# Layer 0 of a fused two-block transformer: the compression network first and on raw fp32 weights in four column groups, with projection chunks, output units and the compressed branch set between the head pairs

## The chip, the cores and the metric

The kernel runs on one core of a Trainium2 chip. The metric is device time in microseconds of the whole program; a lower one is better. PE is TensorE (matmuls; its weight loads are listed apart), DVE VectorE, ACT ScalarE, POOL GpSimd, SP SyncE, which issues the weight DMAs.

## The reference

Two blocks of two layers each work on 256 tokens of width 1024. Only the attention of the very first layer is touched:

```python
h = rms_norm(x, attn_norm[0]); z = h @ w_in_e[0]         # 1024 -> 2072 columns
# z: 8 query heads aq | kc vc ks vs kw vw (2 kv heads each) | gates | 8 query heads bq | bk bv
kc = silu(blocks(akc + pe_k) @ wk1) @ wk2                # "compression network": 15 blocks of 32
vc = silu(blocks(avc + pe_v) @ wv1) @ wv2                # tokens, 2048 -> 256 -> 64, for k and for v
a_out = g0 * softmax(aq kc^T) vc                         # compressed branch
      + g1 * softmax(rope(aq) rope(ks)^T) vs             # selected branch (all blocks at 256 tokens)
      + g2 * softmax(rope(aq) rope(kw)^T) vw             # window branch
b_out = softmax_with_sink(rope(bq) rope(bk)^T, band 128) bv
x = x + concat(a_out, b_out) @ w_out_e[0]                # then the feed-forward, and three more layers
```

## The kernel before

All weights come from HBM as fp32 in "units" of up to 128x1024 elements, in the order of the list `UNITS`. SP loads unit n into slot n mod 8 of `w_raw` once unit n-8 has been used. ACT then rounds each unit to fp32r (`w_hi`, L618) and DVE subtracts (`w_lo`, L1025); together these are called the split of a unit. PE multiplies with three matmuls per tile, lo\*hi, hi\*hi and hi\*lo (`product`, L1731 to L1733). `AHEAD` = 4 is the number of units by which the splits run ahead of their use. A matmul on plain fp32 operands stands in the trace as two records.

A "chunk" is a block of output columns of a projection, collected in two PSUM banks (one for each 128 tokens) and then copied out by ACT and DVE, which is called taking it. `w_in_e` has five chunks: 0 to 2 of 512 columns, 3 and 4 of 268, each of four units. The activation transposes that attention needs (`prep0`, eleven "fills" of a PSUM bank, each four PE transposes) are copied into `reg` by ACT and DVE in turn.

Layer 0 runs in this order: norm, chunks 0 and 1, transposes 0 to 3, chunk 2, transposes 4 to 6, chunk 3, transpose 7, chunk 4; then the compression network's first matrices (`cmp_k_w1` and `cmp_v_w1`, four units each, L1731 with 32 columns of `bt_hi`/`bt_lo` stationary and 256 columns of weights streaming); transposes 8 to 10; the rest of the network (L2050, L2055, L2060), the compressed scores (L2071) and their softmax; then the attention of 24 "instances" (16 of selected and window heads, 8 sink heads), and then the output projection `w_out_e`, two chunks of four units.

The attention is a software pipeline over steps s (`attention` on PE, ACT and DVE), one instance a step. For an instance PE makes scores (L1927, for two instances at once), DVE adds the mask and finds the row maximum (L1167), ACT does the exponential (L733, L735), DVE forms the factor and scales the probabilities (L1257 to L1265), PE transposes them (L1968, 3 transposes), ACT copies the even ones and DVE the odd ones (L1191), PE multiplies with v (L1953, two instances at once) into a bank of a head pair, and ACT and DVE (L1284) write the hi and lo half of the pair's output. Meanwhile PE's queue holds nothing but attention. All engines run their queues strictly in the written order, and semaphores join them.

The attention of the second layer (`attn1`, `heads_1`) is written in another way: a list `HEADS_1` sets a common order for the three engines, in which units of the projections stand between head pairs.

## Time before, and its profile

| | |
|---|---|
| runs | 998.20, 994.24, 1003.98 us; median 998.2 us |
| span of the profiled execution | 996.8 us (its own time is not listed apart; the median lies 1.4 us above its span) |
| PE / PE weight load busy | 913.4 / 774.3 us (92% / 78%) |
| DVE / ACT / POOL busy | 655.8 / 493.0 / 81.1 us (66% / 49% / 8%) |
| mean granted clock of TensorE | 0.973 of full speed |

Times of rows are microseconds from the start of the span. A row's busy time of PE includes the drain of the last matmul; what a matmul costs in a stream is the distance from start to start.

### The profile page before, as it was taken

How to read it: one execution, taken by the hardware profiler on the slowest of the kernel's cores; microseconds unless marked ns; L12 is line 12 of the kernel's file. 1: busy time of each engine (PE TensorE's matmuls, PEld its weight loads, DVE VectorE, ACT ScalarE, POOL GpSimd, SP SyncE). 2: the span in 40 equal slices, each digit the busy share in tenths (PEclk: the TensorE clock that was granted, in tenths of full speed). 3: DMA queues.
4: the chain of work that ended last, by engine and by line, in shares of the span. 5: the costliest groups of instructions: out<-in, count | busy, mean ns of one | idle time of the engine just before them, and what ended most of it. 6: DMA issues, size and time to landing. Idle time of an engine off the chain costs nothing. (4 is left out here: it accounts for less than half of the span.)

```text
span 996.8 us, 14710 instructions
## 1 busy us (share of the span) xinstructions
PE 913.4 (92%) x5572; PEld 774.3 (78%) x5572; DVE 655.8 (66%) x1221; ACT 493.0 (49%) x902; POOL 81.1 (8%) x87
## 2 busy tenths in 40 slices
PE   4897779999999999999999999998988789889887
PEld 3785447899998878776799999886887468668755
DVE  4778994655555458876755556447876947787454
ACT  5444662545454335476554555334544635455651
POOL 2000000000000000000000000004643000220010
PEclk9998979999999999999999999999998999999799
DMA  9464003566656647523656656657752026533101
GB/s 332 141 204 168 1 1 113 163 190 191 192 189 210 189 152 216 174 94 107 177 171 189 200 173 212 190 154 199 242 177 95 1 69 201 169 106 118 52 1 43
DMA packets 96790, 148.69 MB, mean 149 GB/s; under 512 B 6272, under 2 KB 59680, under 8 KB 96592
## 3 DMA queue, kind: packets, MB, share of 16 engines
q1 hardware_dynamic: 94512, 140.50, 44.8%
q10 hardware_dynamic: 1296, 4.83, 1.5%
q0 software_dynamic: 912, 2.41, 0.9%
q8 instruction: 45, 0.74, 0.3%
q14 instruction: 25, 0.20, 0.1%
HBM read 146.67 MB, written 1.05 MB: 148 GB/s over the span
## 5 line engine op out<-in xcount | busy, mean ns | idle before, releaser
L1025 DVE TENSOR_TENSOR w_lo<-w_raw,w_hi 128x1024 fp32r<-128x1024 f32 (+2 forms) x269 | 319.9, 1211 | 139.3 <-ACT w_hi L618 135.7
L618 ACT ACTIVATE w_hi<-w_raw 128x1024 fp32r<-128x1024 f32 (+2 forms) x269 | 274.4, 1042 | 152.6 <-DMA w_raw<-in_w_gate_up 61.4
L1731 PE MATMUL ps<-hT_hi,w_lo 128*128 128x256 f32 x704 | 199.6, 284 | 2.5 <-DVE w_lo L1025 1.9
L1732 PE MATMUL ps<-hT_hi,w_hi 128*128 128x256 f32 x704 | 199.2, 283 | 0.0
L1733 PE MATMUL ps<-hT_lo,w_hi 128*128 128x256 f32 x704 | 199.2, 283 | 0.0
L1731 PE MATMUL ps<-w_hi,hT_lo 128*128 128x512 f32 (+3 forms) x448 | 174.2, 389 | 11.1 <-DVE w_lo L1025 4.4
L1733 PE MATMUL ps<-w_lo,hT_hi 128*128 128x512 f32 (+3 forms) x448 | 170.4, 380 | 0.0
L1732 PE MATMUL ps<-w_hi,hT_hi 128*128 128x512 f32 (+3 forms) x448 | 170.1, 380 | 0.0
L1731 PEld LDWEIGHTS ps<-hT_hi,w_lo 128*128 128x128 f32 x704 | 135.1, 192 | 3.2 <-ACT z L687 2.1
L1732 PEld LDWEIGHTS ps<-hT_hi,w_hi 128*128 128x128 f32 x704 | 135.1, 192 | 0.0
L1733 PEld LDWEIGHTS ps<-hT_lo,w_hi 128*128 128x128 f32 x704 | 135.1, 192 | 0.0
L1731 PEld LDWEIGHTS ps<-w_hi,hT_lo 128*128 128x128 f32 x448 | 85.0, 190 | 31.0 <-issue 6.4
L1733 PEld LDWEIGHTS ps<-w_lo,hT_hi 128*128 128x128 f32 x448 | 84.8, 189 | 15.7
L1732 PEld LDWEIGHTS ps<-w_hi,hT_hi 128*128 128x128 f32 x448 | 85.2, 190 | 14.2
L1731 PE MATMUL ps<-w_hi,hid_lo 128*128 128x512 f32 x176 | 69.5, 395 | 0.0
L1733 PE MATMUL ps<-w_lo,hid_hi 128*128 128x512 f32 x176 | 69.4, 395 | 0.0
L1732 PE MATMUL ps<-w_hi,hid_hi 128*128 128x512 f32 x176 | 69.4, 395 | 0.0
L1968 PE MATMUL ps<-table,prob 128*128 128x128 f32 x248 | 44.7, 311 | 23.8 <-DVE prob L1265 22.3
L1968 PEld LDWEIGHTS ps<-table,prob 128*128 128x128 f32 x248 | 29.6, 154 | 44.2 <-DVE prob L1265 34.3
L1927 PE MATMUL ps<-reg 64*128 64x256 f32 (+2 forms) x288 | 48.3, 430 | 4.9 <-DVE reg L1074 1.7
L530 POOL TENSOR_TENSOR small<-small 128x1 f32<-128x1 f32 x10 | 5.6, 556 | 528.6 <-DVE small L1032 528.6
L672 ACT ACTIVATE z<-ps 128x512 f32<-128x512 f32 (+3 forms) x20 | 11.2, 561 | 70.1 <-PE ps L1733 70.1
(239 smaller groups left out, 1189.6 us busy)
## 6 DMA issues: line engine op xcount, KB each, us to landing
w_raw<-in_w_gate_up SPq DMA_DIRECT2D x176, 256.0 KB, 4.4
w_raw<-in_w_down SPq DMA_DIRECT2D x44, 512.0 KB, 4.2
w_raw<-in_w_in_e SPq DMA_DIRECT2D x38, 512.0 KB, 4.7
w_raw<-in_w_qkv_o SPq DMA_DIRECT2D x24, 512.0 KB, 4.3
w_raw<-in_w_in_o SPq DMA_DIRECT2D x20, 512.0 KB, 3.7
w_raw<-in_w_out_e SPq DMA_DIRECT2D x16, 512.0 KB, 4.9
w_raw<-in_w_out_o SPq DMA_DIRECT2D x16, 512.0 KB, 3.5
w_raw<-in_w_in_e SPq DMA_DIRECT2D x8, 268.0 KB, 2.7
```

The lines of the kernel that those rows point to most:

```text
L530: g.tensor_tensor(rstd[:, t:t + 1], ms[:, t:t + 1], halfs[:, 0:1], ALU.pow)\
L618: n.activation(w_hi[:, u % RING, 0:size], w_raw[:, u % RING, 0:size], ACT.Copy).then_inc(hi_ready, 1)
L672: n.activation(dst[0][:, 0, lo:lo + w], ps[:, BANK[d], 0:w], ACT.Copy).then_inc(acc_free[0], 1)
L1025: v.tensor_tensor(w_lo[:, u % RING, 0:size], w_raw[:, u % RING, 0:size], w_hi[:, u % RING, 0:size].bitcast(F32), ALU.subtract).then_inc(lo ...
L1731: m.matmul(o, lhs[1], rhs[0], start=start, stop=False)
L1732: m.matmul(o, lhs[0], rhs[0], start=False, stop=False)
L1733: return m.matmul(o, lhs[0], rhs[1], start=False, stop=stop)
L1927: ins = m.matmul(o, it["q"][:, t * P:(t + 1) * P], it["k"][:, 0:w], start=True, stop=True)
L1968: ins = m.transpose(ps[:, TB + f % 2, col:col + P], prob[:, i % 4, 256 * t + kt * P:256 * t + kt * P + P], ident)
```

## The change

The network's weights come before chunks 3 and 4 in the stream, k and v units alternating, and are no longer split. Its first matrices are multiplied by plain fp32 matmuls on `w_raw`, each with 32 columns of `bt` (fp32, now in `z`) stationary. Four such matmuls, for k and v and for even and odd rows, write the partition groups 0, 32, 64 and 96 of one PSUM bank. The halves are folded together by a matmul with a small table `fold`, which also transposes, and silu is applied after it.

A list `HEADS_0` sets the order of all three engines from there on, with entries for a piece of the network ("M"), scores ("S"), scaling ("SC"), transposes ("T"), v ("PV"), units of chunks 3 and 4 ("unit"), units of `w_out_e` ("out"), the compressed branch ("HT", "KV", "CS", "CSOFT", "CT", "CMP"), rope of the sink heads ("ROPE") and the output halves ("MIX"). Factors are formed for two instances at once, and ACT alone copies the transposed probabilities. The compressed branch is added to a pair's bank after its other two, not before. `cmp` transposes 4 to 6 move into the middle of chunk 2.

```diff
-    projection("w_in_e")
-    chunk("cmp_k_w1", 0, 16, 256)
-    chunk("cmp_v_w1", 0, 16, 256)
+    projection("w_in_e", (0, 1, 2))
+    for k in range(0, 16, 4):
+        out.append(("cmp_k_w1", 0, k, 4, 256))
+        out.append(("cmp_v_w1", 0, k, 4, 256))
+    projection("w_in_e", (3, 4))
...
+HEADS_0 = [("M", 0), ("M", 1), ("prep", 7), ("S", 0), ("M", 2), ("M", 3), ("H1",),
+           ("S", 1), ("SC", 0), ("unit", 3, 0), ("T", 0), ("HT",), ("unit", 3, 1),
+           ("S", 2), ("SC", 1), ("PV", 0), ("unit", 3, 2), ("T", 1), ("KV",), ("unit", 3, 3), ("take", 3),
+           ("S", 3), ("SC", 2), ("PV", 1), ("unit", 4, 0), ("T", 2), ("CS",), ("unit", 4, 1),
+           ("S", 4), ("SC", 3), ("PV", 2), ("unit", 4, 2), ("T", 3), ("CSOFT",), ("unit", 4, 3), ("take", 4),
+           ("S", 5), ("SC", 4), ("CT",), ("PV", 3), ("CMP", 0), ("T", 4), ("CMP", 1), ("MIX", 0),
+           ("S", 6), ("SC", 5), ("ROPE", 0), ("PV", 4), ("T", 5), ("MIX", 1),
+           ("S", 7), ("SC", 6), ("ROPE", 1), ("PV", 5), ("CMP", 2), ("T", 6), ("MIX", 2),
+           ("prep", 8), ("prep", 9), ("prep", 10), ("SC", 7),
+           ("S", 8), ("PV", 6), ("T", 7), ("out", 0), ("S", 9), ("SC", 8), ("PV", 7), ("CMP", 3), ("T", 8), ("MIX", 3),
+           ("S", 10), ("SC", 9), ("PV", 8), ("T", 9), ("MIX", 4), ("out", 1),
+           ("S", 11), ("SC", 10), ("PV", 9), ("T", 10), ("MIX", 5),
+           ("SC", 11), ("PV", 10), ("T", 11), ("MIX", 6), ("out", 2), ("PV", 11), ("MIX", 7)]
...
+            two = [FIRST[name, 0] + 2 * k for name in WHOLE]
...
+            for l in range(0, 4, 2):
+                for s in range(2):
+                    for odd in range(2):
+                        g = 32 * (2 * s + odd)
+                        ins = m.matmul(ps[g:g + 32, H1, 0:256], bt[:, s, 4 * k + l + odd, :], raw[s][:, l + odd, :],
+                                       start=k == 0 and l == 0, stop=k == 3 and l == 2)
+            ins.then_inc(units_used, 2)
...
-            for n in range({"attn1": 3, "attn3": 4}.get(stage, 0), 4):
+            for n in range({"attn0": 3, "attn1": 3, "attn3": 4}.get(stage, 0), 4):
```

PE's queue from the end of the network's first matrices to the first probability transposes, before. `tmp` is the hidden layer, `w_58` the second matrices, `reg` the transposed activations, `extra` the compressed probabilities.

```order
L1710 MATMUL ps<-table,extra 128x128 [waits t_drained_even]
...
L2050 MATMUL ps<-table,tmp 128x32 [waits h1,acc_free_1,acc_free_0]
...
L2055 MATMUL ps<-small,w_58 128x30 [waits small_in,h1k]
...
L2060 MATMUL ps<-w_58,hA 128x64 [waits h1v]
...
L2071 MATMUL ps<-small,reg 128x15 [waits kc_sb,t_drained_odd,t_drained_even]
...
L1927 MATMUL ps<-reg 128x128 x2
...
L2082 MATMUL ps<-table,extra 128x128 [waits t_drained_odd,pcmp]
...
L1927 MATMUL ps<-reg 128x128 [waits max_ready]
...
L1968 MATMUL ps<-table,prob 128x128 [waits t_drained_even,probs_ready]
```

The same queue now, from the first piece of the network to the transposes of head pair 0:

```order
L2179 MATMUL ps<-w_raw,z 32x256 [waits slot_full_4,acc_free_1,slot_full_5,acc_free_0,blocks]
L2179 MATMUL ps<-w_raw,z 32x256 x7
L2179 MATMUL ps<-w_raw,z 32x256 [waits slot_full_6,acc_free_1,slot_full_7,acc_free_0,blocks]
...
L1850 MATMUL ps<-table,extra 128x128 [waits t_drained_odd,kw_ready]
...
L2067 MATMUL ps<-reg 128x128 [waits t_drained_even,t_drained_odd,acc_free_1,acc_free_0]
...
L2179 MATMUL ps<-w_raw,z 32x256 [waits slot_full_0,acc_free_1,slot_full_1,acc_free_0,blocks]
...
L2179 MATMUL ps<-w_raw,z 32x256 [waits slot_full_2,acc_free_1,slot_full_3,acc_free_0,blocks]
...
L2067 MATMUL ps<-reg 128x128 [waits max_ready,t_drained_odd,t_drained_even]
...
L2104 MATMUL ps<-table,prob 128x128 [waits t_drained_even,probs_ready]
...
L2189 MATMUL ps<-table,tmp 128x64 [waits t_drained_even,h1]
```

The first scores have moved ahead of everything that depends on the network, and between the last score row shown and the transposes a unit of chunk 3 stands.

DVE's queue for two instances of the selected branch before (the mask rows, which come as pairs, are left out):

```order
L1257 RECIPROCAL fac<-den 128x2
L1260 TENSOR_TENSOR fac<-fac,small 128x2
L1264 TENSOR_SCALAR prob<-prob,fac 128x128
L1265 TENSOR_SCALAR prob<-prob,fac 128x256
L1191 COPY probT<-ps 128x384
L1025 TENSOR_TENSOR w_lo<-w_raw,w_hi 128x1024
```

and now, for head pair 3, with a piece of the compressed softmax and a split behind it:

```order
L1446 RECIPROCAL fac<-den 128x4
L1449 TENSOR_TENSOR fac<-fac,small 128x4
L1452 TENSOR_SCALAR prob<-prob,fac 128x128
L1453 TENSOR_SCALAR prob<-prob,fac 128x256
...
L1105 TENSOR_TENSOR w_lo<-w_raw,w_hi 128x1024
L1490 TENSOR_REDUCE small<-small 128x16
L1491 TENSOR_SCALAR small<-small 128x16
L1492 RECIPROCAL small<-small 128x16
```

The factor is one chain for both instances, the copy of `probT` has left DVE, and work that stood ahead of the attention stands inside it.

## Rows read from the trace of the kernel before

**Rows 1.** Busy time by engine in stretches: core, busy us (instructions), clock, DMA share, GB/s.

```profile
core 0: us, PE busy (x) PEld busy (x) DVE busy (x) ACT busy (x) POOL busy (x), PEclk, DMA share, GB/s
56.84:95.47 38.63, 31.45 (x268) 29.12 (x266) 34.16 (x72) 20.64 (x27) 0.00 (x0) 0.93 0.68 223
95.47:152.70 57.23, 42.94 (x268) 25.75 (x268) 52.66 (x236) 34.80 (x127) 0.00 (x0) 0.81 0.00 1
...
125.00:150.00 25.00, 18.69 (x106) 10.91 (x108) 23.68 (x111) 15.87 (x60) 0.00 (x0) 0.74 0.00 1
...
417.35:468.10 50.75, 47.06 (x293) 34.77 (x293) 38.44 (x134) 34.18 (x101) 0.00 (x0) 1.00 0.32 102
```

**Rows 2.** Timeline of PE, layer 0: start, busy us, instruction, idle before it.

```profile
56.84 0.37 PE L1731 MATMUL ps<-w_hi,hT_lo 128*128 128x268 f32 x1
...
62.93 0.60 PE L1710 MATMUL ps<-table,extra 128*128 128x128 f32 x4
...
70.64 0.28 PE L1731 MATMUL ps<-w_hi,bt_lo 128*32 128x256 f32 x1
...
81.42 0.28 PE L1733 MATMUL ps<-w_lo,bt_hi 128*32 128x256 f32 x1
...
84.66 1.09 PE L1710 MATMUL ps<-table,z 128*128 128x128 f32 x8 [2.96 <-DVEq L1328]
...
88.94 2.57 PE L2071 MATMUL ps<-small,reg 64*128 64x15 f32 x32
...
174.14 1.32 PE L1721 MATMUL ps<-table,hA 128*128 128x128 f32 x8
```

**Rows 3.** Waits from 56.84 to 152.70: total us, times, longest.

```profile
PE ps L1968 <- DVE prob L1265: 13.5, 13, 2.0
ACT prob L733 <- DVE negm L1167: 13.5, 10, 2.4
```

**Rows 4.** Timeline of DVE, one split and one attention instance of layer 0.

```profile
110.55 1.22 DVE L1025 TENSOR_TENSOR w_lo<-w_raw,w_hi 128x1024 fp32r<-128x1024 f32 x1
111.68 0.28 DVE L1167 CUSTOM_DVE_ANT_0 prob<-ps,table 128x128 f32<-128x128 f32 x1
...
112.24 0.16 DVE L1257 RECIPROCAL fac<-den 128x2 f32<-128x2 f32 x1
...
112.63 0.29 DVE L1264 TENSOR_SCALAR prob<-prob,fac 128x128 f32<-128x128 f32 x1
...
113.09 0.42 DVE L1284 TENSOR_TENSOR hT_lo<-ps,hT_hi 128x256 fp32r<-128x256 f32 x1
```

**Rows 5.** Timeline of DVE, ahead of the attention: small splits, network input, rope, gates.

```profile
44.99 2.59 DVE L1025 TENSOR_TENSOR w_lo<-w_raw,w_hi 128x536 fp32r<-128x536 f32 x4
...
60.22 4.60 DVE L1317 TENSOR_TENSOR tmp<-reg,pe_sb 64x240 f32<-64x240 f32 x8
...
78.84 0.68 DVE L1117 TENSOR_TENSOR tmp<-z,table 128x512 f32<-128x512 f32 x1
...
82.68 0.29 DVE L1117 TENSOR_TENSOR tmp<-z,table 128x128 f32<-128x128 f32 x1
...
84.70 0.17 DVE L1330 TENSOR_SCALAR small<-gains 128x8 f32<-128x8 f32 x1
```

**Rows 6.** Timeline of PE in the interleaved attention of `attn1`: one step.

```profile
443.71 0.87 PE L1953 MATMUL ps<-probT,z 128*64 128x256 f32 x8
444.51 0.93 PE L1927 MATMUL ps<-reg 64*128 64x128 f32 x8
445.37 0.87 PE L1968 MATMUL ps<-table,prob 128*128 128x128 f32 x6
446.00 0.48 PE L1731 MATMUL ps<-w_hi,hT_lo 128*128 128x512 f32 x1
...
448.95 0.87 PE L1953 MATMUL ps<-probT,z 128*64 128x256 f32 x8
```

**Rows 7.** Timeline of PE: an fp32 matmul on the whole array; scores at the lower clock.

```profile
110.61 0.60 PE L1941 MATMUL ps<-extra,hA 128*128 128x256 f32 x2
...
127.98 1.65 PE L1927 MATMUL ps<-reg 64*128 64x128 f32 x8
```

More of the change, by code:

```diff
@@ L96 @@
     LAST[_u[:2]] = _n + 1
+WHOLE = ("cmp_k_w1", "cmp_v_w1")
+SPLIT, _n = [], 0
+for _u in UNITS:
+    _n += _u[0] not in WHOLE
+    SPLIT.append(_n)
 DENSE, _d = {}, 0
@@ L399, in instances @@
                                     bias=mask_rows(0), v=(z0, vlo + HD * (h // 4), HD), causal=True, half=h % 2,
-                                    pair=h // 2, first=False, last=br == 1, gate=(h, br + 1)))
+                                    pair=h // 2, first=br == 0, last=False, gate=(h, br + 1)))
             for h in range(8):
@@ L1299, in _ @@
         drain("prep0", range(0, 4))
-        chunk("w_in_e", 2, z0)
-        rotate(heads(z0[:, :, 1024:1152]), [kd[:, :, 6:8, 0, :], kd[:, :, 6:8, 1, :]], rope, 2, 32)
-        dve.sem_inc(sem("kw_ready"), 1)
+        split(LAST["w_in_e", 2])
         drain("prep0", range(4, 7))
@@ new lines, in maximum_0 @@
+        def maximum_0(p):
+            i = INST0["attn0"] + 2 * p
+            h = INST["attn0"][2 * p].get("sink")
+            if h is None:
+                maximum("attn0", 2 * p)
+                maximum("attn0", 2 * p + 1)
+                return
+            for j in (2 * p, 2 * p + 1):
+                ins = masked("attn0", j)
+            link(ins)
+            link(v.tensor_tensor(negm[:, i:i + 2, :], negm[:, i:i + 2, :],
+                                 bc(nsink[:, h:h + 2].unsqueeze(2), [P, 2, 2]), ALU.min))
+            dve.sem_inc(max_ready, 2)
+            v.tensor_tensor(esink[:, h:h + 2, :], negm[:, i:i + 2, :],
+                            bc(sinks[:, h:h + 2].unsqueeze(2), [P, 2, 2]), ALU.add).then_inc(sem("sink_shift"), 1)
@@ new lines, in heads_0 @@
+        def heads_0():
+            for what, *at in HEADS_0:
+                if what == "unit":
+                    split(FIRST["w_in_e", at[0]] + at[1] + AHEAD)
+                elif what == "out":
+                    split(FIRST["w_out_e", 0] + at[0] + AHEAD)
+                elif what == "take":
+                    take(DENSE["w_in_e"] + at[0], z0, *COLS["w_in_e"][0][at[0]], LAST["w_in_e", at[0]])
+                elif what == "prep":
+                    drain("prep0", at)
+                elif what == "S":
+                    maximum_0(at[0])
+                elif what == "SC":
+                    scale_0(at[0])
+                elif what == "KV":
+                    compressed_values()
+                elif what == "CS":
+                    compressed_scores()
+                elif what == "CSOFT":
+                    compressed_probs()
+                elif what == "ROPE":
+                    rope_0(at[0])
+                elif what == "MIX":
+                    mix_low("attn0", (4 * at[0] if at[0] < 4 else 2 * at[0] + 8) + (3 if at[0] < 4 else 1))
@@ L2089, in _, with hidden_units @@
-        attention("attn0", compressed)
+        transpose_blocks("prep0", range(6, 7))
+        unit("w_in_e", 2, d + 2, 2)
+        unit("w_in_e", 2, d + 2, 3)
+        def hidden_units(k):
+            pe.wait_ge(sem("blocks"), 1)
+            for t in range(NT):
+                pe.wait_ge(acc_free[t], DENSE["w_in_e"] + 2)
+            two = [FIRST[name, 0] + 2 * k for name in WHOLE]
+            for u in two:
+                pe.wait_ge(slot_full[u % RING], LANDED[u])
+            raw = [w_raw[:, u % RING, :].rearrange("p (l n) -> p l n", l=4) for u in two]
+            for l in range(0, 4, 2):
+                for s in range(2):
+                    for odd in range(2):
+                        g = 32 * (2 * s + odd)
+                        ins = m.matmul(ps[g:g + 32, H1, 0:256], bt[:, s, 4 * k + l + odd, :], raw[s][:, l + odd, :],
+                                       start=k == 0 and l == 0, stop=k == 3 and l == 2)
+            ins.then_inc(units_used, 2)
@@ L2290, in tables @@
         "rope_part": rotation(*turned(pos, 16, 500000.0)),
+        "fold": np.kron(np.eye(2), np.tile(np.eye(32), (2, 1))),
     }
```

435 lines of the change are left out of this document (261 added, 174 removed).

## Prediction

> **What bounds the kernel now.** I read three views: the busy times by engine in stretches, then PE's timeline in layer 0 for its fixed points, then the waits. Most of the program is PE at full clock with hardly a gap; the stretch of this change is not. From the end of the transposes behind chunk 2 (56.84) to the first matmul of the output projection (152.70) 95.86 us pass. In the attention proper, the second of the two stretches, DVE is busy 52.66 of 57.23 us, PE 42.94 at a mean clock of 0.81, and the weight DMAs stand still [rows 1]. PE's transposes wait 13.5 us for the scaled probabilities there, and the exponential on ACT as long for the row maximum [rows 3]: DVE sets the pace, and its queue is full of small operations. In the first stretch PE's dense work is the chunks and then the network (70.64 to 81.42); it waits 2.96 us for the rope of the sink heads and then walks a chain of small steps to the first scaled probabilities [rows 2]. So two resources are used one after the other: first PE with splits, then DVE with a half empty PE. The attention of `attn1`, where units stand between head pairs, is the pattern to compare with: PE is busy 47.06 of 50.75 us, DVE 38.44, clock 1.00 [rows 1].
>
> **The fixed points.** Up to 56.84 both kernels do the same PE work: transposes 4 to 6 only change places with half of chunk 2. Their sources are older than chunk 2's second half, so I cost that at nothing; if they were late, PE would stand for about as long as one fill takes, 0.35 us to the next matmul (62.93, where 0.60 holds the drain). The second fixed point is the norm transpose near the end of the output projection, at 174.14 [rows 2]. The distance is 117.3 us. I work out the new one.
>
> **PE's sum.** In the interleaved step of `attn1` v takes 0.80 us (443.71 to 444.51), scores 0.86, the six transposes 0.63, and a unit of twelve 512-column matmuls 2.95 (446.00 to 448.95) [rows 6]. Three output units: 8.9. A 268-column unit: chunk 3 took 6.1 us for four (56.84 to 62.93), 1.5 each [rows 2]; in a stream a 512-column matmul takes 0.23 (93 of them from 152.70 to 174.14, [rows 2]), twelve 2.77, so changing over to and from attention costs a unit of `attn1` 0.2; I take 1.7; eight of them 13.8. Twelve pairs of scores, transposes and v: 12 x (0.86 + 0.63 + 0.80) = 27.5. Four fills at 0.35: 1.4. Compressed scores 2.4 (88.94, [rows 2]); its 32 records give 0.08 a record for the small matmuls, so the second matrices (12 records) 1.0, the fold 0.3, transposes of the compressed probabilities 0.5. Four whole-array fp32 matmuls of the compressed branch, 0.53 each (0.60 with the drain, [rows 7]): 2.1.
>
> The network's first matrices are the term that the trace doesn't show in its new form: 32 fp32 matmuls of 256 columns on 32 columns of the array. The bounds: one after the other, 32 x 0.53 = 17 us; four at a time, 8 x 0.53 = 4.2 us. What speaks for four at a time is v in [rows 6]: four fp32 matmuls of 256, 256, 128 and 128 columns, into two column groups of 64, take 0.80 us, where one of 256 alone takes 0.53, and so 768 columns one after the other 1.6. Two groups therefore run side by side. I take 4.2; the old form took 10.8 (70.64 to 81.42).
>
> The Trainium skill (TensorEngine Tiling, "Column Tiling" under "When to Use Tiling") gives a fourfold tiling for a stationary operand of 32 columns; by that the term is the same 4.2. The same page ("Key Properties") says that changing the tiling mode drains TensorE, which speaks against pieces between head pairs: each unit would pay for its drain. The 0.2 us that a unit of `attn1` loses agrees with it.
>
> PE's sum is 8.9 + 13.8 + 27.5 + 1.4 + 2.4 + 1.0 + 0.3 + 0.5 + 2.1 + 4.2 = 62.1 us.
>
> **DVE's sum.** One instance before: mask and maximum 0.56 (111.68 to 112.24), factor 0.39, scaling 0.46 (to 113.09); a full split 1.13 (110.55 to 111.68) [rows 4]. A pair now: 2 x 0.56 + 0.39 + 2 x 0.46 = 2.43. The copy of the odd transposes is gone. Twelve pairs 29.2, and the sink links of four some 0.4 each: 30.8. Eight small splits at 0.65 (2.59 for four, [rows 5]): 5.2; six output splits: 6.8. The eight network splits of 1.13 are gone, and so is the halving of the network's input. Rope of the sink heads and its keys 5.9 (78.84 to 84.70), rope of the window keys like the keys there (82.68 to 84.70) 2.0 [rows 5]; The rest is short operations, read off the DVE timeline one by one and put in as estimates: gates 0.9, taking three chunks 1.6, fills 2.0, the compressed branch's copies, scores and softmax 4.5, eight low halves 2.7. Together 62.4 us. Both engines are thus loaded alike, where before DVE alone carried 86.8 us of the stretch and PE 74.4 (sums of [rows 1]).
>
> ACT carried 20.64 + 34.80 = 55.4 us of the old stretch [rows 1]. It loses the network's eight roundings (some 8) and gains twelve copies (some 5) and three output roundings: about as before, 55, still the least loaded of the three. One thing is new in its queue: the silu of the hidden layer stands between exponentials, with a table load before and behind it, so that pair 2's exponentials come later. I allow 2 us for it, within the next item.
>
> **From sums to a length.** Neither sum is the length, since pairs pass PE, DVE, ACT, DVE, PE in turn. I lay it out in three pieces. (a) Ahead of the first unit: DVE takes chunk 2, ropes the window keys, makes the gates and drains transpose 7, 4.3 us; scores, mask, exponentials of two pairs and the first small split follow, about 7 us more, under which the four pieces of the network fit (4.2): 11.4. The network's input (4.60 us of DVE, [rows 5]) is built under the second half of chunk 2; without that cover it would add up to 4.6. (b) Four steps with two units each: DVE 2.43 + splits 1.3 to 2.3 + 1 to 1.7 for the compressed branch; PE 0.86 + 0.63 + 0.80 + 3.5 and up to 2.4. Both are near 5.7: 22.8. (c) Seven steps without small units and the tail: DVE has 31 us there (rope included), PE 31 with the output units. `attn1` took 52.6 us (417.35 to its last v) for PE work of 48.6 by the same prices (ten units, eight pairs, two fills), a factor of 1.08, where only PE was full; with two full engines I take 1.25: 38.8. In all 73.0 us, with PE at 85%.
>
> Then the fourth unit of chunk 0 and chunk 1 up to the norm transpose: 57 matmuls of 0.23: 13.1, and 0.4 for the last output half, an estimate. 73.0 + 0.4 + 13.1 = 86.5 against 117.3: 30.8 us are gained. The profiled span becomes 996.8 - 30.8 = 966.0; by the same difference the median becomes 998.2 - 30.8 = 967.4. I take 967.5. Behind the fixed point nothing is changed, and the weight ring is full again by then, as before.
>
> **Rivals.** (1) *It runs as tightly as `attn1`*: the longer sum, 62.4, times 1.08 = 67 us. Gain 36 or 37, time 962; one that keeps PE full in (a) too could reach 959. For it: the same kind of list does it there. Against: there DVE had 12 us to spare. (2) *The column groups don't run side by side*: the network costs 17 and not 4.2; some 4 of the difference hide under the DVE chain of (a). Cost 9, time 976. For it: four groups appear nowhere in the trace. Against: two do. (3) *The three engines wait for each other in turn*: a pair's chain is closed in each step, and ACT's table loads and the splits standing ahead of exponentials lengthen it. Were each step only as good as before, with PE at 75%, the length is 62.1/0.75 = 83; gain 21, time 977; at 70% 983. (4) *TensorE stays at its lower clock (slower than before)*. In 125 to 150 the mean granted clock was 0.74, and scores took 1.65 us at 1.2 GHz instead of 0.93 at 2.4 GHz [rows 1, 6, 7]. If the small fp32 matmuls and the gaps between the engines' turns kept it at 1.2 GHz through the whole stretch, PE's work would grow by that ratio of 1.77 to 110 us, and the stretch to 123.5: 6 us more than 117.3, time 1004. It decides from a PE length of 103.8 (117.3 less 13.5), at which the whole gain is gone. Against: in `attn1`, with the same mixture, the clock was 1.00 throughout [rows 1].
>
> The Trainium skill (TensorE: Matmul & The Clock Gate, "What's actually happening") calls the slow clock the default, from which activity releases TensorE. That would make rival (4) fade with every unit placed between pairs; the 0.74 of the stretch with the idle PE and the 1.00 of `attn1` agree.
>
> (5) *Nothing of it shows*, since the ends are set elsewhere: PE is followed by PE up to the end, and a PE that comes 31 us earlier to the feed-forward layer finds its weights in the ring. I see no cover for it.
>
> **Chances.** My forecast, 964 to 972: 0.47; rival 1: 0.18; rivals 2 and 3 with times of 972 to 985: 0.28; both at once, up to 995: 0.03; rivals 4 and 5: 0.04. The range that leaves out no more than 2 in 10 is 958 to 980: rival 1 whole, the network serial, or PE at 74%. A measurement of this kernel tells apart about 1%, so faster by over 1% means below 988.2: 0.94; within 1%: 0.04; slower: 0.02.
>
> **What would show it.** In the profile after: M's eight matmuls about 1.1 us a piece (4.3 if serial); the first unit of chunk 3 about 11 us behind the first network matmul; the last v of layer 0 near 130 and the norm transpose near 143; clock near 1.00 but for the steps with rope; splits and DMA going on through the attention; the same durations behind it. Wrong would make it: a clock under 0.8 in the stretch, PE waiting for probabilities in every step by more than 1 us, or an ACT queue in which weights not yet landed hold up the exponentials behind them.

## The result, and the profile of the changed kernel

| | |
|---|---|
| time | 996.2 us (median of 19; 994.5 to 1003.1), before on the same chip 1002.5 us |
| ratio to before | 0.9955, 95% interval 0.9938 to 0.9973 |
| span of the profiled execution | 997.9 us (before 996.8) |
| norm transpose (second fixed point) | 172.49 us (before 174.14 [rows 2], forecast 143.3) |

The change gained 4.5 us, not 31. In this trace 1.65 us of that are seen at the norm transpose; the spans behind it differ from profile to profile by more than the rest (818 to 826 us over all kernels below), so I compare kernels by two numbers: the ratio, and the **distance** from the first network matmul to the norm transpose. Here it is 172.49 - 57.51 = 115.0 us; the forecast in this form is 86.5. A distance comes from one execution, and executions of one kernel differ: the profiled one of the changed kernel took 999.7 us, 3.4 above its median, that of e14 below 978.4 us, 4.0 below its own. So a difference of 2 or 3 us in distance alone shows little.

The busy times by engine (length, then PE, weight load, DVE, ACT, GpSimd, with counts, clock, DMA share, GB/s) in the three pieces of the prediction, ahead of the first unit, steps with units, the rest to the last v, and all of it; the row "57.51:158.80" answers to [rows 1]:

```profile
57.51:71.87 14.36, 7.88 (x85) 4.01 (x85) 8.44 (x34) 6.34 (x22) 0.00 (x0) 0.83 0.66 208
71.87:102.61 30.74, 28.99 (x216) 24.93 (x216) 17.38 (x64) 18.41 (x49) 0.00 (x0) 0.86 0.32 112
102.61:158.80 56.19, 39.76 (x238) 26.87 (x237) 35.67 (x141) 27.56 (x90) 0.00 (x0) 0.85 0.11 34
57.51:158.80 101.29, 76.63 (x538) 55.81 (x537) 61.49 (x238) 52.31 (x159) 0.00 (x0) 0.85 0.25 82
```

DVE's 61.5 us and ACT's 52.3 are what the sums said (62.4 and 55). The length is not: 14.4, 30.7 and 56.2 us against 11.4, 22.8 and 38.8. In the middle piece PE is busy 28.99 of 30.74 us, at a granted clock of 0.86: there the miss is PE's own work, not waiting. In the last piece no engine is busy for more than 40 of 56 us, the mark of engines that take turns. PE's 76.6 us hold the lower clock: 0.85 here.

PE's timeline at the fixed points, the answer to [rows 2]:

```profile
57.51 1.93 PE L2179 MATMUL ps<-w_raw,z 128*32 128x256 f32 x32
63.37 3.48 PE L2179 MATMUL ps<-w_raw,z 128*32 128x256 f32 x32
71.87 0.56 PE L1871 MATMUL ps<-w_hi,hT_lo 128*128 128x268 f32 x1 [4.07 <-issue]
172.49 1.32 PE L1861 MATMUL ps<-table,hA 128*128 128x128 f32 x8
```

The waits between 56 and 160 us (total, times, longest), the answer to [rows 3]:

```profile
ACT prob L833 <- DVE negm L1292: 22.6, 7, 6.0
DVE prob L1292 <- PE ps L2067: 15.9, 7, 5.6
DVE hT_lo L1370 <- ACT hT_hi L802: 12.5, 7, 3.9
...
PE ps L2104 <- DVE prob L1453: 10.3, 6, 3.3
```

This is new. Before, PE waited for DVE and DVE for hardly anybody (52.66 of 57.23 us busy [rows 1]). Now each waits for the other: ACT for DVE's maximum, DVE's masks (L1292) for PE's scores (L2067), DVE's low half (L1370) for ACT's high half (L802), PE's transposes (L2104) for DVE's scaling (L1453).

### The profile page after: what moved, and what is told of

It is laid out like the page before. It is cut to its first block and busy times, and to the rows that moved or that the text cites. A ratio compares the mean times of both kernels' runs of the same rounds, so it can differ in the third digit from the quotient of the medians.

```text
span 997.9 us, 14606 instructions
## 1 busy us (share of the span) xinstructions
PE 908.7 (91%) x5540; PEld 769.5 (77%) x5540; DVE 633.8 (64%) x1157; ACT 488.3 (49%) x904; POOL 80.4 (8%) x87
## 5 line engine op out<-in xcount | busy, mean ns | idle before, releaser
L1105 DVE TENSOR_TENSOR w_lo<-w_raw,w_hi 128x1024 fp32r<-128x1024 f32 (+1 forms) x261 | 310.2, 1211 | 130.0 <-ACT w_hi L651 125.9
L651 ACT ACTIVATE w_hi<-w_raw 128x1024 fp32r<-128x1024 f32 (+1 forms) x261 | 266.2, 1041 | 137.9 <-DMA w_raw<-in_w_gate_up 51.9
L1871 PE MATMUL ps<-w_hi,hT_lo 128*128 128x512 f32 (+3 forms) x448 | 177.9, 397 | 14.3 <-issue 4.1
L1873 PE MATMUL ps<-w_lo,hT_hi 128*128 128x512 f32 (+3 forms) x448 | 172.6, 385 | 0.0
L1872 PE MATMUL ps<-w_hi,hT_hi 128*128 128x512 f32 (+3 forms) x448 | 172.6, 385 | 0.0
L1871 PEld LDWEIGHTS ps<-w_hi,hT_lo 128*128 128x128 f32 x448 | 87.0, 194 | 35.6 <-issue 11.5
L1873 PEld LDWEIGHTS ps<-w_lo,hT_hi 128*128 128x128 f32 x448 | 86.8, 194 | 16.3
L2104 PE MATMUL ps<-table,prob 128*128 128x128 f32 x248 | 41.0, 301 | 21.9 <-DVE prob L1453 10.3
L2104 PEld LDWEIGHTS ps<-table,prob 128*128 128x128 f32 x248 | 29.5, 151 | 36.1 <-DVE prob L1351 16.4
L2067 PE MATMUL ps<-reg 64*128 64x256 f32 (+2 forms) x288 | 43.3, 391 | 7.2 <-DVE reg L1154 3.1
```

The lines of the kernel that those rows point to most:

```text
L651: n.activation(w_hi[:, u % RING, 0:size], w_raw[:, u % RING, 0:size], ACT.Copy).then_inc(hi_ready, 1)
L1105: v.tensor_tensor(w_lo[:, u % RING, 0:size], w_raw[:, u % RING, 0:size], w_hi[:, u % RING, 0:size].bitcast(F32), ALU.subtract).then_inc(lo ...
L1871: m.matmul(o, lhs[1], rhs[0], start=start, stop=False)
L1872: m.matmul(o, lhs[0], rhs[0], start=False, stop=False)
L1873: return m.matmul(o, lhs[0], rhs[1], start=False, stop=stop)
L2067: ins = m.matmul(o, it["q"][:, t * P:(t + 1) * P], it["k"][:, 0:w], start=True, stop=True)
```

## The experiments

All kernels but one compute the same; most only put the entries of `HEADS_0` in another order, for all engines or for one. "Turn" below is a closed circle of waits: each engine's next piece stands behind one that waits for another engine. The medians come from several chips; what can be compared is the ratio, which is taken against the kernel before on the same chip.

| kernel | median, us | ratio to before (95%) | distance, us |
|---|---|---|---|
| changed kernel | 996.2 | 0.9955 (0.9938-0.9973) | 115.0 |
| e1 scaling a step earlier | 1002.6 | 1.0002 (0.9973-1.0032) | 120.4 |
| e2 mixing a step later | 1011.2 | 1.0091 (1.0061-1.0120) | 130.4 |
| e5 scores first (PE) | 998.3 | 0.9939 (0.9916-0.9961) | 116.8 |
| e7 low half late (DVE) | 996.6 | 0.9948 (0.9917-0.9979) | 117.9 |
| e8 compressed copy | 996.1 | 0.9923 (0.9894-0.9951) | 115.0 |
| e18 first unit early | 996.0 | 0.9948 (0.9917-0.9980) | 112.2 |
| e10 = e5 + e7 + e8 | 993.8 | 0.9916 (0.9889-0.9942) | 110.1 |
| e11 = e10, rope spread | 989.7 | 0.9886 (0.9843-0.9929) | 110.4 |
| e12 = e11, first unit early | 986.8 | 0.9862 (0.9806-0.9917) | 105.8 |
| e13 = e12, rope on GpSimd | 985.4 | 0.9864 (0.9808-0.9920) | 103.7 |
| e14 = e12, rope left out | 982.4 | 0.9828 (0.9768-0.9888) | 100.7 |
| e15 = e12, masks ahead | 987.4 | 0.9875 (0.9825-0.9925) | 103.7 |
| e16 = e13 + e15 | 986.8 | 0.9878 (0.9817-0.9939) | 106.6 |
| e3 sequential | 1011.7 | 1.0079 (1.0051-1.0108) | 131.0 |
| e4 = e3, scaling earlier | 1008.3 | 1.0068 (1.0042-1.0094) | 127.7 |
| e6 = e3, scores first | 1012.8 | 1.0087 (1.0055-1.0119) | 131.7 |
| e17 = e3, low half late | 1009.8 | 1.0079 (1.0052-1.0107) | 131.6 |
| e9 = e3, both | 1000.9 | 0.9990 (0.9960-1.0020) | 120.3 |

### First theory: the scaling stands too late

**e1**, every scaling at the end of its own pair's step:

```diff
-           ("S", 3), ("SC", 2), ("PV", 1), ("unit", 4, 0), ("T", 2), ("CS",), ("unit", 4, 1),
-           ("S", 4), ("SC", 3), ("PV", 2), ...
+           ("S", 3), ("PV", 1), ("unit", 4, 0), ("T", 2), ("CS",), ("unit", 4, 1), ("SC", 3),
+           ("S", 4), ("PV", 2), ...
```

> The list of the attention is only put in another order: each pair's scaling stands at the end of its own step, as in `attn1`, and no longer behind the maximum of the next pair. The same instructions run. Lock step (my theory): in the changed kernel PE's scores of the next pair stand behind the transposes of the last one, these wait for the scaling on VectorE, and the scaling stands behind the maximum, which waits for the scores; so PE and VectorE take turns, and PE waits 10.3 us for probabilities and VectorE 15.9 us for scores between 56 and 160 us. With the scaling a step earlier PE finds its probabilities ready: its wait for them falls under 4 us, the norm transpose comes 8 to 14 us earlier than 172.5, and the time is 983 to 989. Rival A (one wait for another): VectorE now stands still while ScalarE takes the exponentials of the same pair, about 2 us a pair, where it was busy with the pair before: time within 5 us of the changed kernel, 991 to 1001, the wait only has another name. Rival B (single long steps: the rope of the sink heads with transposes 8 to 10 took 11.9 us, the compressed branch 9.5): these stay as long as they are, gain under 3 us.

PE's wait for probabilities went from 10.3 to 1.0 us, and the distance grew by 5. The waits of this kernel:

```profile
ACT prob L833 <- DVE negm L1292: 27.3, 7, 7.6
...
DVE den L1445 <- ACT small L854: 7.4, 4, 1.9
...
PE ps L2089 <- ACT probT L845: 7.2, 3, 4.7
...
PE ps L2104 <- DVE prob L1453: 1.0, 1, 1.0
```

Rival A was right, though the time lies 1.6 us above its range: DVE now stands still for the exponentials of the same pair (7.4 us). Removing the wait that names the bound is not removing the bound. My theory in this form fell.

**e2**, mixing (ACT's high half and DVE's low half) a step later on both engines:

```diff
-           ("S", 6), ("SC", 5), ("ROPE", 0), ("PV", 4), ("T", 5), ("MIX", 1),
+           ("S", 6), ("MIX", 0), ("SC", 5), ("ROPE", 0), ("PV", 4), ("T", 5),
```

> Only the mixing of the head pairs (gates and sums into the high and low half of the output, ScalarE, then VectorE) is moved one step later, behind the scores of the next pair. VectorE waits 12.5 us for ScalarE's high halves between 56 and 160 us in the changed kernel, because these stand behind two exponentials and two copies, and the mask of the next pair stands behind that wait. If this wait sets the pace: it falls under 4 us, 6 to 9 us are gained, 987 to 990. By the lock-step theory of PE and VectorE it is a side branch: it falls as much, but the loop through scores, maximum, scaling and transposes remains, 2 to 4 us gained, 992 to 995. If it is only a place where VectorE would wait anyway, nothing changes: 995 to 998.

Missed by every expectation: 13.6 us slower than the changed kernel by the ratios. The high half now stands behind the exponentials of the next pair on ACT, and DVE, which reaches the low half sooner than ACT the high half, holds its scalings back: up to the last v its wait for the high half rose from 10.3 to 13.7 us and its wait for scores from 15.9 to 25.0. That this is the whole of the loss is a reading of the waits, not shown by itself. A wait is moved past an engine's queue only if the partner's entry does not move with it.

**e3**, no interleaving at all, and **e4**, the same with the scaling early:

```diff
+HEADS_0 = [("M", 0), ("M", 1), ("M", 2), ("M", 3), ("H1",), ("unit", 3, 0), ... ("take", 4), ("HT",), ("KV",),
+           ("ROPE", 0), ("ROPE", 1), ("prep", 8), ... ("CS",), ("CSOFT",), ("CT",), ("S", 0),
+           ("S", 1), ("SC", 0), ("T", 0),
+           ("S", 2), ("SC", 1), ("PV", 0), ("T", 1), ...
```

> No interleaving: network, chunks 3 and 4, compressed keys, scores and softmax and the rope come first, then the twelve pairs in the changed kernel's order, and the three output units last. The same instructions. So of the change only the network on unrounded weights in four column groups is left, with its splits gone. If the interleaving brings what its matmuls cost (eight units of chunks 3 and 4 at 1.5 us and three output units at 2.95 us hidden under the attention, 21 us), this is 15 to 21 us slower than the changed kernel: 1011 to 1017. By the lock-step theory the pieces only lengthen the steps, and the attention runs no slower without them: 992 to 1000, and the gain of 1.65 us at the norm transpose is then less than the network alone (10.8 us on PE before, under 4.2 after) should give.

> As the sequential kernel, with each pair's scaling at the end of its own step. Lock step: twelve steps lose the turn through VectorE, some 0.6 us each: 5 to 8 us faster than the sequential kernel. Rival A (one wait for another): nothing stands between the maximum and the scaling of a pair on VectorE here, so it waits for both exponentials in each step, 2 us: 5 to 15 us slower than the sequential kernel. The pair of this run and the scaling moved in the interleaved kernel tells whether work between the pairs is what makes an early scaling free.

e3 is 12.4 us slower than the changed kernel (ratios 1.0079 and 0.9955). So the interleaving does bring something, of the 21 us of matmuls that it hides a good half; my 992 to 1000 was wrong. e4 lies 3.3 us below e3 in distance and within the uncertainty in time: neither side.

What e3 gives is a clean turn. PE between the scores of two pairs that follow each other, with nothing else beside them:

```profile
118.83 0.93 PE L2067 MATMUL ps<-reg 64*128 64x128 f32 x8
119.69 0.87 PE L2089 MATMUL ps<-probT,z 128*64 128x256 f32 x8
122.01 1.01 PE L2104 MATMUL ps<-table,prob 128*128 128x128 f32 x6 [1.46 <-DVE prob L1453]
122.95 0.93 PE L2067 MATMUL ps<-reg 64*128 64x128 f32 x8
```

122.95 - 118.83 = 4.12 us a pair: scores 0.86, 2.32 to the end of masks and scaling on DVE, transposes 0.94, and only then the next scores. PE's work in it is 2.6 us. From the scores of the second pair to the last v e3 takes 58.5 us (108.62 to 167.1), the old pipeline 56.2 (96.51 to 152.7), at nearly the same granted clock (0.79 and 0.81). But the old one has eight full splits of DVE in it ([rows 4] has one, 1.13 us, so some 9 us of DVE), and e3 has none before its last microsecond. The new common order thus takes somewhat longer than the order that it replaces, with far less work on DVE (32.8 us busy for 51.6), and the prediction had taken over only its busy times.

### Second theory: two turns of nearly one length

A second circle runs through ACT: masks, exponentials 1.9, copies 0.85, high half 0.3, low half 0.4 on DVE, masks. The two circles share DVE's masks. What they add up to where a pair is mixed, 4.3 us, is seen in e6 below. Four kernels open one or both, in the sequential form (e6, e17, e9) and in the interleaved one (e5, e7, e10).

**e5 and e6**, on PE alone:

```diff
+PE_0 = reordered([(("S", 2), ("T", 0)), (("S", 3), ("T", 1)), (("S", 4), ("T", 2)), ...   # S k+2 ahead of T k
```

> Only on TensorE, and only in order: the scores of pair k+2 stand ahead of the transposes of pair k (all but pair 8), where they stood behind them. The other engines keep their lists. In the sequential kernel a pair took 4.12 us (118.83, 122.95, 127.06), which is one turn: scores 0.86, then 2.32 through the masks and the scaling on VectorE, then transposes 0.94. Theory (the turn is closed by TensorE's own order): with the scores under the scaling a turn loses up to 0.9 us; in the interleaved kernel there are some six turns that no unit fills, so the norm transpose comes 4 to 7 us earlier than 172.5 and the time is 988 to 993. VectorE's wait for scores (15.9 us in the changed kernel) falls below 8. Rival (the single long chains, the compressed branch ahead of pair 6, the rope ahead of pair 8, and the low half that waits for ScalarE, set the pace): within 3 us of the changed kernel, 994 to 999.

> The sequential kernel (network, chunks 3 and 4, rope and compressed branch first, then the pairs, then the output units) with the same change of order on TensorE alone, scores of pair k+2 ahead of the transposes of pair k. No unit disturbs the turn here, so this is the clean measure of it. Theory: 4.12 us a pair become 3.2 to 3.5, 8 to 10 us in all, time 1000 to 1005 against 1011.7 for the sequential kernel. Rival (ScalarE's exponentials, 1.9 us, copies 0.85 and high half 0.3 a pair are the turn, or the transposed probabilities of a pair come too late for its v): 3.9 us a pair or more stay, under 3 us gained.

**e7 and e17**, on DVE alone:

```diff
+DVE_0 = reordered([(("MIX", 0), ("SC", 5)), (("MIX", 1), ("SC", 6)), ...   # behind the masks of the next pair
```

> Only on VectorE, and only in order: the low half of an output pair (which waits for ScalarE's high half) stands behind the masks of the next pair and no longer ahead of them; ScalarE and TensorE keep their lists. In the experiment that moved the whole mixing one step later, ScalarE's high half moved behind the next exponentials too, and the time rose by 15 us over the changed kernel. If the wait of VectorE for the high half (12.5 us in seven waits) delays the masks: it falls under 5 us, the norm transpose comes 4 to 8 us earlier, time 988 to 993. Rival (VectorE would wait for scores there anyway, since these stand behind the transposes): the wait only changes its name, 994 to 999.

> The sequential kernel with the second of the two orders alone: on VectorE the low half of an output pair behind the masks of the next pair; TensorE as in the sequential kernel. The first alone gave nothing (1012.8 against 1011.7), both together 9 to 11 us. Theory (two closed turns of nearly one length): the turn through TensorE, 4.12 us, stays, so at most 1 to 3 us are gained, 1008 to 1011, and the wait for scores grows by what the wait for the high half loses. Rival (the low half alone was the cause, and TensorE's order is indifferent): 1001 to 1003, as both together.

**e9**, both in the sequential kernel:

> The sequential kernel with both changes of order: on TensorE the scores of pair k+2 ahead of the transposes of pair k, and on VectorE the low half of an output pair behind the masks of the next pair. The first alone brought undisturbed pairs from 4.12 to 3.26 us but pairs with a mixing stayed at 4.3 (131.71, 136.01) and the whole gained nothing. Theory (two closed turns of nearly one length stand side by side, TensorE with VectorE 4.12 us and ScalarE with VectorE 4.3 us where a mixing falls, so that opening one alone shows nothing): with both open pairs 5 to 10 take 3.5 to 3.9 us, the last v stands 5 to 8 us ahead of the sequential kernel's 166.28, time 1003 to 1007. Rival (ScalarE's own work a pair, exponentials, copies, high half, 3.2 us and its start waits, or the low clock, hold it): within 3 us of 1012.

e6 alone, PE's pairs without mixing, and then one with it:

```profile
120.27 0.93 PE L2078 MATMUL ps<-reg 64*128 64x128 f32 x8
123.53 0.93 PE L2078 MATMUL ps<-reg 64*128 64x128 f32 x8
...
131.71 0.93 PE L2078 MATMUL ps<-reg 64*128 64x128 f32 x8 [0.33 <-DVE negm L1303]
...
136.01 0.93 PE L2078 MATMUL ps<-reg 64*128 64x128 f32 x8 [0.34 <-DVE negm L1303]
```

3.26 us in place of 4.12 where no mixing falls, but 4.30 where one does, and the total gained nothing (1.0087 against 1.0079; 1012.8 us, where 1000 to 1005 was expected). The 0.86 us gained are just the scores. What is left is a third circle, which the theory did not name: `prob` has four slots, two pairs, so DVE's masks of pair k+2 wait until PE has transposed pair k, and with the scores out of the way the transposes stand directly ahead of the masks:

```profile
121.13 0.87 PE L2115 MATMUL ps<-table,prob 128*128 128x128 f32 x6
...
121.85 0.29 DVE L1303 CUSTOM_DVE_ANT_0 prob<-ps,table 128x128 f32<-128x128 f32 x1 [0.78 <-PE ps L2115]
```

e17 gained nothing either (1.0079). Both together gained 8.9 us by the ratios and 10.7 in distance (1000.9 us, where 1003 to 1007 was expected); part of it is PE's clock (busy 94.1 us in e3, 88.1 in e9, for the same work). The waits of DVE in e6, in e17 and then in e9:

```profile
DVE hT_lo L1381 <- ACT hT_hi L813: 14.2, 7, 3.9
...
DVE prob L1303 <- PE ps L2115: 7.8, 5, 2.7
...
DVE prob L1303 <- PE ps L2078: 4.8, 2, 2.9
```

```profile
DVE prob L1303 <- PE ps L2078: 22.8, 12, 3.4
...
DVE hT_lo L1381 <- ACT hT_hi L813: 3.7, 2, 2.0
```

```profile
DVE prob L1303 <- PE ps L2115: 10.2, 9, 2.5
...
DVE prob L1303 <- PE ps L2078: 4.8, 2, 2.9
...
DVE hT_lo L1381 <- ACT hT_hi L813: 2.9, 2, 1.4
```

Up to its last v DVE waited 13.8 us in e3 for scores and 13.3 for the high half, 27.1 together. e17 takes the second to 3.7 and the first rises to 22.8: 26.5. e6 takes the first to 4.8, but 7.8 us of waiting for the transposes (L2115) stand beside it, and the second is 14.2: 26.8. Each opened circle hands its time to another. In e9 the three come to 17.9, and the largest of them, 10.2, is the third circle's. In the interleaved kernel the exchange is alike: e7 12.5 to 5.6 and 15.9 to 25.6; e5 15.9 to 4.8, with 4.3 for the transposes, and 12.5 to 17.7. Both came out as their rivals said (996.6 and 998.3 us, where 988 to 993 was expected). Shown, in the sequential kernel, is this: the two changes of order alone give 0 and 0, together 9. That closed circles are the reason rests on the waits. No run gives `prob` more slots, so what the third circle costs is not known.

### Single chains

In the changed kernel the scores of pairs 5 to 11 start 9.5, 4.9, 11.9, 5.2, 4.6 and 7.6 us apart. The two longest distances are the compressed branch ahead of pair 6 and the rope ahead of pair 8.

**e8**, and **e10**, which holds e5, e7 and e8:

```diff
+PE_0 = reordered([(("T", 4), ("CMP", 0))])
+ACT_0 = reordered([(("CT",), ("S", 5))])
```

> Two entries change places: TensorE does the transposes of pair 4 ahead of the first compressed product instead of behind it, and ScalarE copies the transposed compressed probabilities ahead of the exponentials of pair 5 instead of behind them. In the changed kernel TensorE waited 3.07 us for that copy (at 108.84) with the transposes of pair 4 behind it, ready since 108.2, and VectorE 3.88 us for the high half behind it (to 112.17), so that pair 6's scores came 9.5 us behind pair 5's. Theory (one misplaced wait costs what it shows): pair 6's scores 3 to 4 us earlier, time 991 to 994. Rival (the time is given back in the next step, where the rope stands): under 1.5 us at the norm transpose.

> The interleaved kernel with three changes of order together that alone gave 0, 0 and some 3 us: scores of pair k+2 ahead of the transposes of pair k on TensorE, low halves behind the next masks on VectorE, compressed copy and transposes of pair 4 moved ahead. Theory of the two turns: more than their sum, norm transpose at 162 to 167 (172.5 in the changed kernel), time 985 to 991. Rival (they go on hiding each other, or the rope ahead of pair 8 takes all back): 992 or more.

In e8 the wait of 3.07 us is gone, but PE's transposes of pair 4 came only at 107.58, 2.13 us of waiting for their scaling, and the distance is the same; the ratio moved by 3 us, within the intervals. The pieces of e10 alone changed the distance by +1.8, +2.9 and 0.0, together by -4.9: more than their sum, as in the sequential kernel, though by the ratios (3.9 us against 5.5 for the sum) this kernel can't show it. Its time of 993.8 lies outside the 985 to 991 expected and in the rival's range.

**e11 and e12**:

```diff
-                rotate(heads(z0[:, :, 1304:1816]), [heads(z0[:, :, 1304:1816])], rope_q, 8, 32)
+                q_ = heads(z0[:, :, 1304 + 256 * part:1560 + 256 * part])    # two parts of four heads
+                rotate(q_, [q_], rope_q, 4, 32)
+ACT_0 = [... ("unit", 3, 0), ("H1",), ("S", 1), ...      # e12: was behind ("SC", 0)
+DVE_0 = [... ("H1",), ("unit", 3, 0), ("S", 1), ...
```

> As the kernel with three orders, and the rope of the sink heads in three pieces of some 2 us, earlier (behind the scalings of pairs 4 and 5, no longer 4 us in a row ahead of pair 7's masks), with transposes 8 to 10 ahead of pair 8, so that the scores of pair 8 follow pair 7 without a chain. In the changed kernel pair 8's scores came 11.9 us behind pair 7's, where its neighbours took 4.9 and 5.2. Theory (a chain of rope, transposes, copies, scores that no other work covers costs its length): 4 to 7 us more than the kernel before it. Rival (VectorE's 6 us of rope delay masks wherever they stand): under 2 us.

> As the kernel with the spread rope, and the split of the first unit of chunk 3 moved on ScalarE ahead of the copy of the hidden layer and on VectorE ahead of the masks of pair 1. In the changed kernel TensorE stood 4.07 us ahead of that unit (71.87), whose rounding stood behind pair 1's exponentials at 70.4. Theory: the unit starts at 68 to 69, 2.5 to 4 us more gained. Rival (the copy of the hidden layer or the exponentials are late instead and the next unit waits): 1 us or less.

e11: no gain in distance (110.1 to 110.4). Pair 8's scores stand 12.0 us behind pair 7's, as before (115.50, 127.52): the rope's wait only changed its place. The lower median is not resolved, and the 4 to 7 us expected did not come. e12: the first unit starts at 69.07, where it was 71.87 in the changed kernel and 71.33 in e11, and the distance falls by 4.6 us.

**e18**, the same edit on the changed kernel alone:

> The changed kernel with nothing but the split of the first unit of chunk 3 moved ahead (on ScalarE ahead of the copy of the hidden layer, on VectorE ahead of the masks of pair 1). On top of the other orders it brought 4.6 us between the first network matmul and the norm transpose. If it is a chain of its own ahead of everything else: 3 to 5 us here too, distance 110 to 112 in place of 115.0, time 991 to 993. If the pairs behind it are what lasts and only wait elsewhere: under 1.5 us.

Distance 112.2, 2.8 us less, and the first unit starts 11.6 us behind the first network matmul (69.99, 58.39) where it was 14.4; the ratio does not show it (0.9948 against 0.9955), and the time is 996.0, not the 991 to 993 expected. In this profile the second half of the network also ran at full clock (1.9 us for 3.5 in the changed kernel), so part of the 2.8 may be the clock. By e12 against e11, where it ran at the lower clock in both, it is a chain of its own of some 2 us. Of the 4.6 us in e12, 2.2 are the first unit's (12.15 behind the first network matmul for 14.34 in e11); the rest came behind it, and why is open.

### What holds the rest

**e13** (rope by `g.tensor_tensor` in GpSimd's program, keys first), **e14** (no rotation), **e15** (masks and scaling ahead of the softmax), **e16** (e13 and e15):

```diff
-           ... ("unit", 4, 2), ("T", 3), ("CSOFT",), ("unit", 4, 3), ("take", 4), ("S", 5), ("SC", 4), ...    # DVE_0
+           ... ("unit", 4, 2), ("T", 3), ("S", 5), ("SC", 4), ("CSOFT",), ("unit", 4, 3), ("take", 4), ...
```

In e15 and e16 ACT's copy of the compressed probabilities ("CT") also moves back behind the exponentials of pair 5.

> As the kernel with the early first unit, but the rope of the sink heads and of their keys is computed by GpSimd, which has nothing to do in this stretch, instead of by VectorE (5.9 us there). No row of these traces shows how long GpSimd takes for such products; if it took twice VectorE's time, some 12 us, it would be done at about 114, when VectorE is done with it now (115.3). Theory (VectorE's busy time is what the pairs 5 to 8 wait for): 3 to 5 us less, 982 to 984. Rival (GpSimd takes over 15 us, or slows VectorE's operations beside it): equal or slower, 987 to 995.

> As the kernel with the early first unit, with the rotation of the sink heads and their keys left out (the keys are only copied, so the output is not the reference's). It bounds what any better place for the rope could bring. VectorE loses 5 us of work. Theory (VectorE's busy time in the pairs 5 to 8 sets the pace): 4 to 6 us less, 981 to 983. Rival (turns between the engines set it, VectorE has slack there): under 2 us, 985 to 987.

> As the kernel with the early first unit, with VectorE doing pair 5's masks and pair 4's scaling ahead of the softmax of the compressed branch, the split and the taking of chunk 4, instead of behind them. There pair 5's scores were done at 96.7 and the masks began at 102.1, TensorE waited 2.13 us for pair 4's probabilities (104.22). Theory (TensorE's wait is the price): 2 to 3 us less. Rival (the rope stands behind chunk 4 and the compressed products behind the softmax, and both are later now): within 1 us.

> The rope on GpSimd and pair 5's masks ahead of the softmax together. If each gives what its theory says, 979 to 982; if the rope's start, behind chunk 4, becomes the chain that pair 8 waits for, no better than the better of the two.

e14 gives back 5.1 us of distance for 5 us of work; by the ratios it is 3.4 us, with intervals that overlap, and its profile is the fastest of its four executions. The scores of pair 8 follow those of pair 7 by 7.2 us, where it was 10.4 in e12, so DVE's work there does count, though its price is not resolved. The stretches of e12 and e14 to the last v:

```profile
56.92:148.99 92.07, 73.76 (x537) 52.31 (x536) 61.31 (x242) 52.55 (x159) 0.00 (x0) 0.89 0.27 90
```

```profile
57.42:144.63 87.21, 69.94 (x538) 50.46 (x537) 55.95 (x231) 52.55 (x159) 0.00 (x0) 0.94 0.30 95
```

PE does the same work in 3.8 us less, with a clock of 0.94 and not 0.89: here what shortened the gaps was paid twice. e13 recovers 2.1 us in distance, which one profile of each kernel can't tell from chance, and nothing in the ratio. The last two of GpSimd's four products of the eight heads:

```profile
109.23 2.35 POOL L619 TENSOR_TENSOR z<-z,table 128x1024 f32<-128x1024 f32 x1
111.66 2.35 POOL L621 TENSOR_TENSOR z<-z,tmp 128x1024 f32<-128x1024 f32 x1
```

DVE needs 1.23 us for each of these. e15 and e16 move nothing beyond the intervals (e16 was expected at 979 to 982 and took 986.8). e12, e13, e15 and e16 can't be told apart; e12 and e13 have the lowest ratios of those that compute everything, and their intervals (0.981 to 0.992) lie wholly below that of the changed kernel.

## Why the prediction was wrong

- **The fixed points and the sums of DVE and ACT held.** Ahead of the first network matmul nothing moved by more than 0.7 us (57.51 for 56.84). The network's first matrices cost 1.93 us for sixteen matmuls of 256 columns, in four column groups; I had 2.1 for as many, and rival 2 is dead. One after the other they would be 16 x 0.53 = 8.5. By the Trainium skill (TensorEngine Tiling, "Column Tiling" under "When to Use Tiling") this is the fourfold tiling; the trace agrees, with 4.4. DVE 61.5 for 62.4, ACT 52.3 for 55.
- **The failed step is "From sums to a length".** The factor 1.25 for the seven last steps was taken from `attn1`'s 1.08 with a surcharge for two full engines. 38.8 us were forecast, 56.2 came, 1.8 times the 31 us of work counted there; this is 17.4 of the 28.3 us missed up to the last v (101.3 for 73.0). The start took 14.4 and not 11.4. The four steps with units took 30.7 and not 22.8, but there PE idled for only 1.8 us, and its work at a clock of 0.86 is the miss. A sum of work holds for a length only if some engine never waits. I never wrote down the turn of one pair. From [rows 4] and [rows 6] it could have been added up: scores 0.86, two masks 1.1, factor and scaling 1.3, transposes 0.63 to 0.94, then the next scores, over 4 us with what passes between engines, where I counted 2.43 of DVE or 2.3 of PE. `attn1` has a unit of 2.95 us in the step of [rows 6], and its turn hides under it; the last seven steps here have three units in all. A length of 4.12 a step does not explain all of the last piece either: its two long chains, 9.5 and 11.9 us from one pair's scores to the next, are 21.4 of 56.2 us.
- **PE's sum at its clock.** 62.1 us was a sum at 2.4 GHz; the row says 76.6 at a mean granted 0.85, an estimated 65 at full clock (76.6 x 0.85). e14, where DVE has less to do and the gaps are shorter, has 69.9 at 0.94 for the same PE work, which speaks for gaps that set part of the clock; but the middle piece, with hardly a gap, stood at 0.86 too, and what set it there is open. Of the 28.3 us missed 14.5 stand as busy PE (by the estimate 3 of work, the rest clock), 13.8 as idle PE (24.7 for 10.9). Rival 4, the low clock throughout, was too strong, and the forecast, which gave the clock no term, too weak.
- **(a) 14.4 for 11.4.** The network's input was ready in time. PE stood for 4.07 us ahead of the first unit, whose rounding on ACT comes behind pair 1's exponentials (it began at 70.39). Moving it gave 2.2 us (e12 against e11) to 2.8 (e18). The second half of the network ran at half the clock (3.48 us for 1.93).
- **Rival 3 was the mechanism, at the wrong price.** "The three engines wait for each other in turn" had 0.28 together with rival 2 and times to 985. I priced it from the old kernel's 75% of PE, which was set by DVE at full load, the other cause. The changed kernel has PE at 76% of 101 us, at a clock of 0.85: the share had held, and the work under it had grown with the clock. What I had named as a sign of being wrong, PE waiting over 1 us for probabilities in every step, came in part: six waits of 10.3 us together, four of them over 1 us. The other sign, a clock under 0.8 in the stretch, did not come (0.85).
- **Not settled.** e12 stands at a distance of 105.8, e14 at 100.7, the forecast at 86.5. Of the 28.5 us missed the orders and the first unit give back 9.2, the rope's work 5.1 more; for the other 14 I have the clock (0.94 in e14 for 1.00), ACT's turn for sink pairs and the four slots of `prob` as candidates (in e12 DVE still waits 7.6 us for transposes before it may write masks), and no experiment. All these are distances of single executions.

## What to carry to other kernels

Before a length is worked out from sums, add up the closed circle of one step: each engine's piece, in the order in which each queue holds them, and each buffer that has to be free first, back to the first; a step is no shorter than its longest circle, whatever the shares say. If two circles are of nearly one length, opening either shows nothing and the waits merely change their names; look for the wait that grows when another falls, and open both. Other work set between the pieces covers a circle only as long as each step has enough of it.

## What the hardware showed

- **GpSimd holds back some of DVE's operations, by whole instructions.** In e13 DVE's product of two SBUF operands and its scaling of `prob` stood while GpSimd's product ran; masks, which read PSUM, and the reciprocal of one small SBUF operand did not. DVE there, with a scaling (0.74 for 0.28) beside an earlier product of GpSimd, masks (0.42) beside that of 109.23 to 111.58, and a reciprocal (0.17) and a factor product beside that of 111.66 to 114.01:

```profile
105.80 0.74 DVE L1499 TENSOR_SCALAR prob<-prob,fac 128x128 f32<-128x128 f32 x1
...
110.55 0.42 DVE L1338 CUSTOM_DVE_ANT_0 prob<-ps,table 128x256 f32<-128x256 f32 x1
...
111.79 0.17 DVE L1493 RECIPROCAL fac<-den 128x4 f32<-128x4 f32 x1
111.99 2.04 DVE L1496 TENSOR_TENSOR fac<-fac,small 128x4 f32<-128x4 f32 x1
...
117.41 0.17 DVE L1496 TENSOR_TENSOR fac<-fac,small 128x4 f32<-128x4 f32 x1
```

  The same product of four elements takes 0.17 us when GpSimd rests and 2.04 beside it, to the end of GpSimd's instruction (114.01). The Trainium skill (SBUF — State Buffer, "SBUF: two separate sides") calls the port pair that the two engines share an exclusive lock, held for the whole instruction, and names DVE operations with two SBUF inputs among those that take it; the trace agrees. From the first network matmul to the norm transpose DVE is busy 71.4 us in e12, 69.0 in e13 and 66.0 in e14, so more than half of what leaving the rope out takes off DVE comes back as held operations; this fits the smaller gain of e13, and no run shows it alone.
- **Four column groups run side by side for fp32 too**: 0.12 us for each matmul of 32 x 256 at full clock (1.00 granted), 0.21 at the lower one (0.53 granted; 3.41 us for sixteen from 63.37 to pair 1's scores at 66.78), against 0.53 for one alone on the whole array ([rows 7]).
